# Transposes ahead of the value products in each turn of the second block's attention

### What is the reference?

```python
s_c = jnp.einsum('bghtd,bgnd->bghtn', qb, kc) * scale + bias_c
p_c = masked_softmax(s_c, rel_c >= 0)
o_c = jnp.einsum('bghtn,bgnd->bghtd', p_c.astype(vc.dtype), vc)
...
s_s = jnp.einsum('bghtd,bgtkd->bghtk', qb, k_sel) * scale + bias_s
p_s = masked_softmax(s_s, (rel_s >= 0)[:, :, None])
o_s = jnp.einsum('bghtk,bgtkd->bghtd', p_s.astype(v_sel.dtype), v_sel)
...
s_w = jnp.einsum('bghtd,bgkd->bghtk', qb, kwb) * scale + bias_w
p_w = masked_softmax(s_w, mask_w)
o_w = jnp.einsum('bghtk,bgkd->bghtd', p_w.astype(vwb.dtype), vwb)
return gb[..., 0:1] * o_c + gb[..., 1:2] * o_s + gb[..., 2:3] * o_w
```

### What was edited?

In a turn the call of `n_tr` stands ahead of that of `n_pv`. The other engines have work in only one of these two stages (`n_pv` is TensorE's alone), so their order stays as it is.

```diff
@@ -508,10 +508,10 @@
                 en.n_qk(2 * s)
                 en.n_qk(2 * s + 1)
             yield
+            if 2 <= s < 38:
+                en.n_tr(s - 2)
             if s >= 3:
                 en.n_pv(s - 3)
-            if 2 <= s < 38:
-                en.n_tr(s - 2)
             if 1 <= s < 37:
                 en.n_scale(s - 1)
             if s >= 11 and s % 9 == 2:
```

### What did one profiled run look like?

How to read it: one execution, slowest core, us unless ns; L and a number is a source line. 1 busy time by engine, 2 the same in 40 slices (tenths; PEclk the granted TensorE clock), 3 DMA queues, 4 the chain that set the end, 5 groups by cost and what they waited for, 6 DMA issues and landing times.

```text
span 1083.1 us, 13983 instructions
## 1 busy us (share of the span) xinstructions
PE 1061.3 (98%) x5474; PEld 849.9 (78%) x5474; DVE 621.6 (57%) x1179; ACT 446.3 (41%) x823; POOL 27.4 (3%) x41
## 2 busy tenths in 40 slices
PE   8999999999999999999999999999999999999997
PEld 7877788888879888888888888889877775666575
DVE  6466655445355666632566653543867774666757
ACT  5344332232345343421334343443445445556640
POOL 0000000000010000000000000200000001000000
PEclk9999999999999999999999999999999999999999
DMA  7421122322331833232232332333111212411012
GB/s 268 159 76 59 60 78 97 97 97 96 121 117 60 315 97 98 89 126 83 89 100 95 100 134 93 117 129 117 59 59 50 87 41 75 179 40 39 21 59 77
DMA packets 29103, 107.06 MB, mean 99 GB/s; under 512 B 3226, under 2 KB 3370, under 8 KB 28400
## 3 DMA queue, kind: packets, MB, share of 16 engines
q1 hardware_dynamic: 24864, 86.13, 23.9%
q0 software_dynamic: 4032, 19.96, 5.3%
q10 hardware_dynamic: 144, 0.10, 0.0%
HBM read 101.44 MB, written 7.36 MB: 100 GB/s over the span
## 4 chain that ended last, share of the span: by engine, by line
PE 92%; DVE 4%; ACT 2%; issue 1%; DMA 1%; SPq 0%; DVEq 0%; ACTq 0%
PE ps L715 26%; PE ps L717 25%; PE ps L716 25%; PE ps L1102 2%; PE ps L1136 2%; PE ps L997 2%; PE ps L1119 1%; PE ps L861 1%; PE ps L834 1%; PE ps L846 1%; PE ps L1069 1%; PE ps L1034 1%; PE ps L986 1%; PE ps L731 1%; DMA XT<-xt 1%
## 5 line engine op out<-in xcount | busy, mean ns | idle before, releaser
L715 PE MATMUL ps<-XH,whi 128*128 128x512 f32 (+1 forms) x864 | 337.3, 390 | 2.7 <-DVE XL L1553 2.7
L717 PE MATMUL ps<-XH,wlo 128*128 128x512 f32 (+1 forms) x864 | 327.4, 379 | 0.0
L716 PE MATMUL ps<-XL,whi 128*128 128x512 f32 (+1 forms) x864 | 327.2, 379 | 0.0
L1540 DVE TENSOR_TENSOR wlo<-raw,whi 128x1024 fp32r<-128x1024 f32 (+1 forms) x158 | 189.3, 1204 | 156.6 <-ACT whi L1199 156.1
L715 PEld LDWEIGHTS ps<-XH,whi 128*128 128x128 f32 x864 | 162.9, 189 | 42.7 <-issue 9.8
L1199 ACT CAST whi<-raw 128x1024 fp32r<-128x1024 f32 (+1 forms) x158 | 161.2, 1027 | 83.6 <-PE ps L717 55.9
L717 PEld LDWEIGHTS ps<-XH,wlo 128*128 128x128 f32 x864 | 163.0, 189 | 31.3
L716 PEld LDWEIGHTS ps<-XL,whi 128*128 128x128 f32 x864 | 163.2, 189 | 27.4 <-issue 0.2
L715 PE MATMUL ps<-whi,GH 128*128 128x512 f32 x176 | 68.8, 391 | 0.0
L716 PE MATMUL ps<-wlo,GH 128*128 128x512 f32 x176 | 68.5, 389 | 0.0
L717 PE MATMUL ps<-whi,GL 128*128 128x512 f32 x176 | 68.5, 389 | 0.0
(11 more groups left out here) (282 smaller groups left out, 1345.1 us busy)
## 6 DMA issues: line engine op xcount, KB each, us to landing
raw<-wp SPq DMA_DIRECT2D x150, 512.0 KB, 3.5
vec_dram<-row_dram POOLq DMA_DIRECT2D x1, 3072.0 KB, 12.8
H<-x POOLq DMA_DIRECT2D x1, 2048.0 KB, 8.1
x_dram<-H POOLq DMA_DIRECT2D x1, 2048.0 KB, 7.7
A<-w1c POOLq DMA_DIRECT2D x2, 1024.0 KB, 6.4
A<-x_dram POOLq DMA_DIRECT2D x1, 2048.0 KB, 12.9
y<-A SPq DMA_DIRECT2D x8, 256.0 KB, 2.0
raw<-wp SPq DMA_DIRECT2D x4, 402.0 KB, 4.7
```

The lines of the kernel that those rows point to most:

```text
L715: self.e.matmul(o, ah, bh, start=start, stop=False)
L716: self.e.matmul(o, ah, bl, start=False, stop=False)
L717: return self.e.matmul(o, al, bh, start=False, stop=stop)
L1540: self.e.tensor_tensor(wlo[BUF[i]][:, 0:w], raw[i % NR][:, 0:w], whi[BUF[i]][:, 0:w].bitcast(F), ALU.subtract).then_inc(sems["lo"], 1)
```

### How long did it take before?

| what | before |
| --- | --- |
| time, median of 3 | 1085.46 us (1085.35 to 1085.88) |
| the profiled execution's own time | 1085.15 us |
| its span | 1083.1 us |
| granted TensorE clock, mean | 0.998 |
| PE busy | 1061.3 us (98%) |
| DVE busy | 621.6 us (57%) |
| ACT busy | 446.3 us (41%) |
| chain that ended last: PE, DVE, ACT | 92%, 4%, 2% |

### Did it help?

New time over old: 0.9952, so close to no change.

The kernel after takes 1079.90 us (median; 1078.79 to 1082.57) where the kernel before takes 1085.46 us (1085.35 to 1085.88): a ratio of 0.9952, 95% interval 0.9940 to 0.9964. The profiled execution took 1079.5 us, its span is 1077.5 us.

What follows compares the result with a forecast made beforehand. The prediction took TensorE, filled with projection products and hardly waiting, to bound this stretch. From 1085.46 us it took 1.5 us for the last turns and 0.3 us around 1012 us, giving 1083.7 us, range 1082.7 to 1085.3 us.

Steps and rivals of the forecast that it cites:

- The change adds and removes no instruction, so only waits can move.: Whole attention stretch: instructions stay the same, so any gain must come from TensorE's waits, 1.5 us for copies and 0.8 for scaling.
- Elsewhere both kinds have slack, and nothing changes.: Turns outside the last ones and those around 1012 us: transposes and value products have slack, so no change in time.
- The last turns, 1.5 us from two waits of 0.73 us.: Last turns: value products twice idle 0.73 us for ScalarE's copies; the new order hides the copies and gives 1.5 us back.
- Around 1012 us, 0.3 us.: First branch's short transposes wait longer for VectorE's scaling, but moved products fill a hole in the scores behind: 0.3 us gain.
- The strongest way to the other side, 0.07 us more at the seams of each turn, 1086.1 us.: Some 34 turns each pay 0.07 us more for first weight loads between products, transposes and scores: 2.4 us; slower by over 0.2%: 0.06.

### Why was the prediction wrong?

The forecast was 1083.7 us, a gain of 1.8 us; measured were 1079.9 us, a gain of 5.6. The direction and the waits of the last turns were right, and the larger part of the gain was missed.

**The main cause.** The new order has one change of weight shape less in each turn, and that is worth 4.1 of the 5.6 us, with no wait for another engine in it. Where two products in a row use the same rows and columns for their weights, TensorE loads the next weights under the running product: those of the first transpose began at 977.30 us, with the last projection product. In a turn the scores use weights of 64 rows and 128 columns, projections and transposes the whole array (the transposes of the first branch, whose weights have 31 columns, behave alike), the value products 64 columns. With the value products between projections and transposes there are four changes in a turn, with them between transposes and scores three. Start to start, a value product stood 0.326 us behind the last projection product, a transpose stands 0.231 us behind it, which is the projections' own pace of 0.232; and the step from the first transpose to the second is about 0.057 us shorter as well (0.109 against 0.166). Of the turns, 30 are clear of waits in both kernels. Each became shorter, by 0.108 to 0.170 us, 4.07 us together.

Three further kernels show that the change of shape is what costs. With value products 128 columns wide in the second and third branch (the second head's probabilities left out) and the old order, a turn with wide products was 0.289 us shorter with nothing reordered, and the kernel took 1080.29 us. With the same products and the new order it took 1077.81 us: the new order changed the turns with wide products by 0.002 us in the mean and made those with narrow ones 0.120 us shorter. With the transposes right behind the scores and the value products still behind the projections, the turns without a wait were 0.186 to 0.215 us shorter than before, although the value product still started 0.326 us behind a projection product.

What happens in the engine during those 0.09 us is not shown. The Trainium skill, "TensorEngine Tiling (Array Packing)", Key Properties, says that changing the tiling mode drains TensorE. The steps of 0.326 against 0.232 us agree with that. Nor is it shown which property of the narrow products counts, since the wide ones changed two things at once: the weight columns, 128 for 64, and the output rows, all 128 in place of the lower and the upper 64 in turn.

**"The change adds and removes no instruction, so only waits can move."** This is the step that failed. The time between two products of one engine belongs to the pair, not to either, and a new order makes new pairs. The trace of the kernel before had the sign: ahead of the weight loads for value products the load path stood idle for 0.37 us under "issue", ahead of those for transposes 0.17, and nearly every turn had both.

**"Elsewhere both kinds have slack, and nothing changes."** The slack was there, and no new wait arose in these turns; but they changed by 4.07 us.

**The last turns, 1.5 us from two waits of 0.73 us.** Right. Both waits are gone, and in the last turns 1.9 us were gained. The other 0.4 us go with two changes of shape fewer behind the last scores, six in place of eight. With the new order in the last turns alone the kernel took 1083.57 against 1085.33 us. With it in all turns but the last ones the two waits were back and the kernel took 1082.73 us.

**Around 1012 us, 0.3 us.** Missed, but small: the two turns there took 8.95 us before and 8.91 after. The wait for the scaling grew from 0.78 to 1.57 us. Of these 0.79 us, 0.43 are the moved short product with the steps around it, 0.24 are a wait of that product for its copy, which is gone and which the forecast had left out, and 0.12 come from a scaling that ended later after the start of the turn's scores. The scores behind shrank from 1.73 to 1.39 us. So the first of the two turns grew from 3.64 to 4.11 us and the second shrank from 5.31 to 4.80.

**The strongest way to the other side, 0.07 us more at the seams of each turn, 1086.1 us.** It named the right place with the wrong sign: about 0.14 us less in each turn. The seams were taken for an uncertainty of either sign and not read, though both steps, 0.33 us into a value product and 0.23 from one projection product to the next, stood in the trace of the kernel before.

### What carries over to other kernels?

On a full TensorE, write down the shape of the weights of each product in a loop (rows and columns in use) and count the changes around it: a saved one gave 0.11 to 0.22 us a turn here, with no wait in the profile. Put work of one shape together, then check which waits the new order makes: with the transposes right behind the scores, the turns free of waits were the shortest of the three orders, and 9.3 us of waits made the kernel 3.3 us slower than before. To price a reordering, read start-to-start steps at each seam, not only the list of waits.

### What did the hardware show that was not expected?

- The first step over a change was longer by nearly the same amount in three pairs. Median steps from start to start: projection to narrow value product 0.326 us against 0.232 to a wide one; transpose to narrow 0.202 against 0.109; narrow to transpose 0.203 against 0.112. The differences are 0.094, 0.093 and 0.091 us. The step behind that one can be longer too, and this part depends on the work: 0.337 in place of 0.232 us for projection products behind scores, 0.166 in place of 0.109 for transposes, 0.133 in place of 0.109 for those with 31 columns. Behind transposes, projection products showed no such cost: the first two steps, 0.028 and 0.316 us, add up to what 0.109 and 0.232 do. This is most of why it paid more to have the transposes behind the scores than behind the projections. The change of number format from the projections (float32r) to the transposes (float32) cost nothing.
- Transposes whose weights have 31 columns, in the first branch, followed the projections at 0.235 us, as if the whole array were in use.
- The kernel after spread more, 1078.79 to 1082.57 us: its executions at a mean clock of 0.994 took 1081.89 and 1082.57 us, the others (0.996 to 0.999) 1078.79 to 1079.90. With the new order in all turns but the last ones, the clock fell to 1.2 GHz for 6.8 us, 1.3 us behind the end of the 1.57 us wait for the scaling, which cost 3.1 us. With wide value products it fell for 6.8 us too, behind a wait of 0.78 us in the old order and of 1.57 us in the new, and so it did with the transposes right behind the scores. In the profiled executions of the kernels before and after, and of the one with the new order in the last turns alone, with waits of 0.78, 1.57 and 0.78 us at that place, it did not. What decides it was not tried.
